# Differential attention as a stream of items over three pairs of banks, and a four-bank feed-forward

**Profile.** The page is one execution under the profiler, slowest core; times in us unless marked ns, Lnnn a source line. Parts: engine busy times, 40 slices in busy tenths (PEclk is TensorE's granted clock), DMA queues, the critical chain, the costliest instruction groups (busy, mean ns, idle before and its releaser), DMA issues.

```text
span 3198.8 us, 35405 instructions
## 1 busy us (share of the span) xinstructions
PE 2813.2 (88%) x12385; PEld 2210.5 (69%) x12385; DVE 1589.7 (50%) x1862; ACT 800.5 (25%) x1362; POOL 1526.3 (48%) x815
## 2 busy tenths in 40 slices
PE   5778889999988786899999886689999889889999
PEld 4466767787765464777786665568888666578887
DVE  4355548555543333657644454643334666463333
ACT  4232211100224343101112224321111465421011
POOL 3221136676543131567665443136666433256664
PEclk8898989999999797999999998789999999899999
DMA  4110016554211010365632221013333211123332
GB/s 109 40 40 26 26 59 191 171 157 145 86 58 54 20 52 28 124 184 164 190 92 79 70 69 46 26 53 99 93 97 99 66 50 49 34 85 93 98 96 76
DMA packets 439410, 271.63 MB, mean 85 GB/s; under 512 B 9738, under 2 KB 425364, under 8 KB 439316
## 3 DMA queue, kind: packets, MB, share of 16 engines
q1 hardware_dynamic: 435136, 266.37, 28.3%
q10 hardware_dynamic: 4180, 3.98, 0.4%
HBM read 268.22 MB, written 2.10 MB: 85 GB/s over the span
## 4 chain that ended last, share of the span: by engine, by line
PE 76%; DVE 12%; ACT 7%; issue 5%; ACTq 0%; DVEq 0%
PE ps L388 20%; PE ps L389 19%; PE ps L390 19%; PE pair L1076 3%; DVE tt L764 2%; DVE arena L499 2%; PE pair L1943 1%; DVE rb L615 1%; PE pair L1443 1%; PE ps L1623 1%; PE ps L1625 1%; PE ps L1624 1%; PE pair L1462 1%; PE pair L1670 1%; PE pair L809 1%
## 5 line engine op out<-in xcount | busy, mean ns | idle before, releaser
L356 POOL TENSOR_TENSOR w_lo<-w_raw,w_hi 128x1024 fp32r<-128x1024 f32 x404 | 995.5, 2464 | 1635.6 <-PE ps L390 1441.8
L388 PE MATMUL ps<-x_hi,w_hi 128*128 128x512 f32 x1776 | 734.6, 414 | 43.2 <-DVE x_lo L668 35.5
L389 PE MATMUL ps<-x_lo,w_hi 128*128 128x512 f32 x1776 | 708.5, 399 | 0.0
L390 PE MATMUL ps<-x_hi,w_lo 128*128 128x512 f32 x1776 | 708.4, 399 | 0.0
L350 POOL TENSOR_SCALAR w_hi<-w_raw 128x1024 fp32r<-128x1024 f32 x404 | 543.2, 1345 | 10.3 <-DMA w_raw<-in_w_in_e_dram 10.3
L388 PE MATMUL ps<-m_hi,w_hi 128*128 128x512 f32 x1280 | 506.9, 396 | 30.3 <-ACT sq L738 29.3
L390 PE MATMUL ps<-m_hi,w_lo 128*128 128x512 f32 x1280 | 503.0, 393 | 0.0
L389 PE MATMUL ps<-m_lo,w_hi 128*128 128x512 f32 x1280 | 502.8, 393 | 0.0
L388 PEld LDWEIGHTS ps<-x_hi,w_hi 128*128 128x128 f32 x1776 | 344.2, 194 | 152.7 <-issue 71.5
L390 PEld LDWEIGHTS ps<-x_hi,w_lo 128*128 128x128 f32 x1776 | 343.1, 193 | 75.5
L389 PEld LDWEIGHTS ps<-x_lo,w_hi 128*128 128x128 f32 x1776 | 345.1, 194 | 69.7 <-issue 5.3
(11 more groups left out here) (345 smaller groups left out, 2815.5 us busy)
## 6 DMA issues: line engine op xcount, KB each, us to landing
w_raw<-in_w_mlp_dram SPq DMA_DIRECT2D x128, 512.0 KB, 4.2
w_raw<-in_mlp_w_dram SPq DMA_DIRECT2D x128, 512.0 KB, 3.9
arena<-in_ada_w_dram SPq DMA_DIRECT2D x96, 512.0 KB, 4.5
w_raw<-in_w_in_ab_dram SPq DMA_DIRECT2D x28, 512.0 KB, 3.7
w_raw<-in_w_in_e_dram SPq DMA_DIRECT2D x24, 512.0 KB, 3.9
w_raw<-in_w_qkv_o_dram SPq DMA_DIRECT2D x24, 512.0 KB, 3.7
w_raw<-in_w_qkv_dram SPq DMA_DIRECT2D x24, 512.0 KB, 3.7
w_raw<-in_w_ple_gate_dram SPq DMA_DIRECT2D x16, 512.0 KB, 3.7
```

Source lines behind the costliest of these rows:

```text
L356: nc.gpsimd.tensor_tensor(w_lo[:, j, :, :], w_raw[:, j, :, :], w_hi[:, j, :, :].bitcast(F32), ALU.subtract).then_inc(w_ready, 1)
L388: nc.tensor.matmul(bank[:, :], w_hi[:, j, k, :], hi[:, k, :], start=(k == 0), stop=False)
L389: nc.tensor.matmul(bank[:, :], w_hi[:, j, k, :], lo[:, k, :], start=False, stop=False)
L390: last = nc.tensor.matmul(bank[:, :], w_lo[:, j, k, :], hi[:, k, :], start=False, stop=(k == ND - 1))
```

**Old kernel.**

- median of 3 runs: 3187.67 us (3187.23 to 3201.05)
- profiled execution: 3200.6 us, span 3198.8 us
- PE busy: 2813.2 us, 88% of the span
- DVE busy: 1589.7 us, 50%
- ACT busy: 800.5 us, 25%
- POOL busy: 1526.3 us, 48%
- attention, 1010 to 1273 us: PE busy 198.87 of 263 us, granted clock 0.82
- second feed-forward, 1300 to 1620 us: PE busy 296.52 of 320 us (1311 matmuls), granted clock 0.97
- stick-breaking attention, 2580 to 2780 us: PE busy 173.75 of 200 us, granted clock 0.91

**Reference program.**

```python
def diff_attention(qkv, q_gain, k_gain, lam_params, sub_gain, lam_init):
    ...
    q = rms_norm(q.reshape(bsz, seq, C_HEADS, 2, C_HEAD_DIM), q_gain) * (C_HEAD_DIM ** -0.5)
    k = rms_norm(k.reshape(bsz, seq, C_HEADS, 2, C_HEAD_DIM), k_gain)
    ...
    def attend(args):
        q_blk, blk = args
        qpos = blk * Q_BLOCK + jnp.arange(Q_BLOCK)
        dist = (qpos[:, None] - kpos[None, :]).astype(jnp.float32)
        logits = jnp.einsum('bqhrd,bkhrd->bhrqk', q_blk, k).astype(jnp.float32) - slopes * dist
        logits = jnp.where(dist >= 0, logits, -jnp.inf)
        probs = jax.nn.softmax(logits, axis=-1)
        attn = probs[:, :, 0] - lam * probs[:, :, 1]
        return jnp.einsum('bhqk,bkhe->bqhe', attn.astype(v.dtype), v)
    ...
    o = rms_norm(o, sub_gain) * (1.0 - lam_init)
...
        hn = rms_norm(h, ln_mlp[layer])
        h = h + jnp.square(jax.nn.relu(hn @ w_mlp1[layer])) @ w_mlp2[layer]
```

**Modification.** The attention becomes a stream of 32 items, one for each head and block, the longest block of a head first. The scores of an item go into one of three pairs of banks, three items ahead. Two further matmuls into the same banks, a scaled identity by a table of distances in fp32r, add slope and mask. DVE takes the maximum of both maps from the banks in one reduction, ScalarE takes the exponential from the banks, DVE combines the maps in place, and the transposed result goes back into the first bank of the pair; the values of a head are four matmuls over all its blocks. Projections, sums and roots of the next heads come from a class that the stick-breaking attention now shares. The feed-forward turns over four banks instead of two; DVE takes the ReLU from the bank, ScalarE squares and copies the high part. The modulation weights are loaded by ScalarE's queue, at a slightly different pace, with the second column sum later.

```diff
-        bank_free = [sem(f"bank_free{b}") for b in range(2)]
+        bank_free = [sem(f"bank_free{j}") for j in range(4)]
...
-            return bank_free[j % 2], 2 * q + j // 2 + 1
+            return bank_free[j], q + 1
...
-                if with_ada(i, quarter) and n >= 4:
-                    for m in ada_pieces_at(n - 4):
-                        ada_load_one(sp, i, quarter, m)
 
         def with_ada(i, quarter):
             return i < 2 and not isinstance(quarter, int)
 
         def ada_pieces_at(n):
 
-
-            return range(16 * n // 11, 16 * (n + 1) // 11) if n < 11 else range(0)
-
-        def ada_load_one(sp, layer, quarter, m):
+            if n < 8:
+                return range(n, n + 1)
+            return range(8 + 8 * (n - 8) // 6, 8 + 8 * (n - 7) // 6) if n < 14 else range(0)
+
+        def ada_load_one(queue, layer, quarter, m):
 
             part, k = divmod(m, ND)
 
-            sp.wait_ge(ada_read, 16 * quarter + (48 * layer + m + 1))
+            queue.wait_ge(ada_read, 16 * quarter + (48 * layer + m + 1))
             src = dram["ada_w_2"][layer][k * P:(k + 1) * P, bass.ds(quarter * 2 * D + part * D, D)]
-            sp.dma_start(ada_w[:, m % 4, :], src).then_inc(ada_load[m % 4], 16)
+            queue.dma_start(ada_w[:, m % 4, :], src).then_inc(ada_load[m % 4], 16)
...
-        def dense(pe, q, j, hi, lo, rhs_ready=None, ks=range(ND)):
+        def dense(pe, q, j, hi, lo, rhs_ready=None, ks=range(ND), wide=False):
 
 
             if ks[0] == 0:
                 pe.wait_ge(*ready(q, j))
-                if not (isinstance(q, int) and q == 0 and j < 2):
-                    pe.wait_ge(bank_free[j % 2], 2 * q + j // 2)
-            bank = ps[j % 2]
+                if j >= 2 and not wide:
+                    pe.wait_ge(bank_free[j - 2], q + 1)
+                elif not (isinstance(q, int) and q == 0):
+                    if j < 2:
+                        pe.wait_ge(bank_free[j + 2], q)
+                    if wide:
+                        pe.wait_ge(bank_free[j], q)
+            bank = ps[j] if wide else ps[j % 2]
...
-        mlp_act = Steps(sem("mlp_act"), [f"hi{n}" for n in range(8)])
-        mlp_dve = Steps(sem("mlp_dve"), sum(([f"square{n}", f"lo{n}"] for n in range(8)), []))
+        mlp_act = Steps(sem("mlp_act"), sum(([f"square{n}", f"hi{n}"] for n in range(8)), []))
+        mlp_dve = Steps(sem("mlp_dve"), [f"lo{n}" for n in range(8)])
         relu = sq
 
         def mlp_quarters(eng, i):
...
 
         def mlp_tensor(pe, i, norm_before):
             for u, q, quarter in mlp_quarters(pe, i):
-                dense_pair(pe, (q, 0), (q, 1), x_hi, x_lo, normed(norm_before))
+                dense_pair(pe, (q, 0), (q, 1), x_hi, x_lo, normed(norm_before), wide=True)
                 for n in range(2, 8):
-                    dense(pe, q + n // 4, n % 4, x_hi, x_lo)
-                dense_pair(pe, (q + 2, 0), (q + 2, 1), m_hi, m_lo, lambda k: mlp_dve.at(u, f"lo{k}"))
+                    dense(pe, q + n // 4, n % 4, x_hi, x_lo, wide=True)
+                dense_pair(pe, (q + 2, 0), (q + 2, 1), m_hi, m_lo, lambda k: mlp_dve.at(u, f"lo{k}"), wide=True)
                 for n in range(1, 8):
                     if n > 1:
-                        dense(pe, q + 2 + n // 4, n % 4, m_hi, m_lo)
-                    if with_ada(i, quarter) and n in (1, 4):
+                        dense(pe, q + 2 + n // 4, n % 4, m_hi, m_lo, wide=True)
+                    if with_ada(i, quarter) and n in (1, 6):
                         ada_sum(pe, i, quarter, n // 4)
 
         def mlp_scalar(act, i, next_norm):
             for u, q, quarter in mlp_quarters(act, i):
+                def ada_loads(n):
+                    if with_ada(i, quarter):
+                        for m in ada_pieces_at(n):
+                            ada_load_one(act, i, quarter, m)
+                ada_loads(0)
+                ada_loads(1)
                 for n in range(8):
-                    qq, j = q + n // 4, n % 4
-                    act.wait_ge(*done(qq, j))
-                    if n >= 2:
-                        act.wait_ge(*mlp_dve.at(u, f"square{n - 2}"))
-                    nc.scalar.activation(relu[:, n % 2, :], ps[j % 2][:, :], ACT.Relu).then_inc(bank_free[j % 2], 1)
-                    act.wait_ge(*mlp_dve.at(u, f"square{n}"))
+                    act.wait_ge(*freed(q + n // 4, n % 4))
+                    if n >= 3:
+                        act.wait_ge(*mlp_dve.at(u, f"lo{n - 3}"))
+                    nc.scalar.activation(tt[:, n % 3, :], relu[:, n % 2, :], ACT.Square).then_inc(*mlp_act(f"square{n}"))
+                    act.wait_ge(*mlp_act.at(u, f"square{n}"))
                     nc.scalar.activation(m_hi[:, n, :], tt[:, n % 3, :], ACT.Copy).then_inc(*mlp_act(f"hi{n}"))
+                    ada_loads(n + 2)
+                for n in range(10, 14):
+                    ada_loads(n)
             if next_norm is not None:
                 for n in range(8):
                     act.wait_ge(*freed(q + 2 + n // 4, n % 4))
...
                     if with_ada(i, quarter):
                         for m in ada_pieces_at(n):
                             ada_product(v, i, quarter, m)
-                for n in range(8):
-                    v.wait_ge(*freed(q + n // 4, n % 4))
-                    if n >= 3:
-                        v.wait_ge(*mlp_dve.at(u, f"lo{n - 3}"))
-                    nc.vector.tensor_tensor(tt[:, n % 3, :], relu[:, n % 2, :], relu[:, n % 2, :],
-                                            ALU.mult).then_inc(*mlp_dve(f"square{n}"))
+                def rest(n):
                     v.wait_ge(*mlp_act.at(u, f"hi{n}"))
                     nc.vector.tensor_tensor(m_lo[:, n, :], tt[:, n % 3, :], m_hi[:, n, :].bitcast(F32),
                                             ALU.subtract).then_inc(*mlp_dve(f"lo{n}"))
+                for n in range(8):
+                    v.wait_ge(*done(q + n // 4, n % 4))
+                    if n >= 2:
+                        v.wait_ge(*mlp_act.at(u, f"square{n - 2}"))
+                    nc.vector.tensor_scalar(relu[:, n % 2, :], ps[n % 4][:, :], 0.0, None, ALU.max
+                                            ).then_inc(bank_free[n % 4], 1)
+                    if n:
+                        rest(n - 1)
                     beside(n)
+                rest(7)
                 for n in range(8):
-                    add_chunk(v, q + 2 + n // 4, n % 4, n, gate_col(layer2, 1, n))
+                    add_chunk(v, q + 2 + n // 4, n % 4, n, gate_col(layer2, 1, n), wide=True)
...
+            def part(self, pe, x, w, ks):
+                if w >= 8:
+                    return
+                n = QKV_ORDER.index((x, w))
+                q, j = self.chunk(x, w)
+                if ks[0] == 0:
+                    pe.wait_ge(*ready(q, j))
+                    pe.wait_ge(*freed(*self.chunk(*QKV_ORDER[n - 1 if n > 2 else 0])))
+                for k in ks:
+                    nc.tensor.matmul(ps[0][:, :], w_hi[:, j, k, :], x_hi[:, k, :], start=(k == 0), stop=False)
+                    nc.tensor.matmul(ps[0][:, :], w_hi[:, j, k, :], x_lo[:, k, :], start=False, stop=False)
+                    last = nc.tensor.matmul(ps[0][:, :], w_lo[:, j, k, :], x_hi[:, k, :], start=False, stop=(k == ND - 1))
+                if ks[-1] == ND - 1:
+                    last.then_inc(mm_done, 1)
+
+            def parts(self, pe, u, i, half):
+
+                x, w, ks = ((("v", u, range(0, 4)), ("v", u, range(4, 8))),
+                            (("q", u + 2, range(0, 3)), ("q", u + 2, range(3, 6))),
+                            (("q", u + 2, range(6, 8)), ("k", u + 2, range(0, 3))),
+                            (("k", u + 2, range(3, 6)), ("k", u + 2, range(6, 8))))[i][half]
+                self.part(pe, x, w, ks)
...
+        def item(g):
+
+            u, i = divmod(g, NT)
+            b = NT - 1 - i
+            return u, i, b, (b + 1) * P
...
+        at_q, at_k = [take([T]) for _ in range(2)], [take([T]) for _ in range(2)]
+        at_v, at_nat = take([T]), take([T])
+        at_pr = [take([2, T]) for _ in range(2)]
+        at_w = take([NT, T])
+        at_bias, at_o, at_sq, at_rb, at_ln = take([T]), take([T]), take([T]), take([T]), take([T])
+        at_dist = sb("at_dist", [P, T], F32R)[:, :]
+        at_eyes = sb("at_eyes", [P, 2, P], F32R)
+        at_eye = [at_eyes[:, i, :] for i in range(2)]
+        at_small = take([4 * 8])
...
         def attn_tensor(pe):
+            f = at_front
+
+            def scores(g):
+                if g >= N_ITEMS:
+                    return
+                u, i, b, n = item(g)
+                if i == 0:
+                    pe.wait_ge(f.q_n, u + 1)
+                    pe.wait_ge(f.k_n, u + 1)
+                    pe.wait_ge(at_eyed, u + 1)
+                if g >= 3:
+                    pe.wait_ge(at_kept, g - 2)
+                for r in range(2):
+                    half = slice(64 * r, 64 * r + 64)
```

(246 more changed lines are left out.)

419 lines of the change are left out of this document (78 added, 341 removed).

**Estimate beforehand.** The prediction took TensorE to bound the kernel, often made to wait where the change acts. 3188 us less 63 (attention) less 24 (feed-forward) is 3101; it predicted 3100 us, between 3072 and 3135.

**After the run.** New time over old: 0.9655, so faster.

The kernel takes 3082.06 us (median of 4 runs, 3075.22 to 3084.7) against 3189.78 us before; the ratio is 0.9655, with a 95% interval of 0.9637 to 0.9673. The profiled execution took 3081.1 us, its span is 3079.3 us.

A forecast was written before the change was run, and what follows sets the result against it.

The forecast's parts named there:

- 63 us in the attention: First attention, reordered as a stream of items: about 53 us saved over seven head steps plus some 10 at head 0's front.
- 24 us in the feed-forwards: Feed-forwards: TensorE's 29.3 us wait for a bank should nearly go, saving 24 us; the last two keep their time.
- the attention's pace: First attention: heads 31 to 32 us apart instead of 39.1, like the second attention's 31.8; seven steps save about 53 us.
- The front of head 0: Start of the first attention: head 0's front, no longer alone in the pipeline, saves some 10 us.
- The average of 39.1 us a head before: First attention before: spacing of heads, 1276.6 less 1003.1 over seven steps, the base for the predicted saving.
- It takes DVE's additions and their waits off the loop: First attention: slope and mask move to two fp32r matmuls per item, costing TensorE 2 us a head at most.
- The smaller number of value matmuls: First attention: ten small value matmuls merge into four; no separate saving given.
- DVE was behind in the first two: Feed-forward: DVE's square (2.24 us), remainder and about one and a half modulation products (2.16) exceed a 5.4 us chunk.
- The waits of 29.3 us: Feed-forward: TensorE waited 29.3 us for a bank the late ReLU held; this should nearly go, 24 us.
- four banks: Feed-forward: with four banks and the square on ScalarE, DVE fits and TensorE's bank wait nearly goes, 24 us.

**Why the prediction was right, and where its steps were off.**

The main cause of the gain is slack in the differential attention: with three pairs of banks, scores run up to three items ahead and across heads, so that the chain of maximum, exponential and combination ends before TensorE needs it. The stage fell from 385.5 to 305.1 us. With two pairs, heads kept apart and the slope on DVE again, and the attention otherwise as after but for the place of one DVE operation, it took 372.2 us, which gives back 67 of the 80 us, and a head 37.65 us, the pace of the kernel before. With two pairs alone, and that operation moved, it took 333.3 us.

Another 14 us of the stage before lie at the border between its two runs of four heads: the kernel before with its heads in one run took 371.6 us there. That this is so close to 372.2 us is partly chance. TensorE is busy for 300.29 us of the stage there and for 286.81 us in the kernel without the slack, which has 24.0 us of waits that the first lacks, for the one bank that dense chunks go through since the change. So 67 and 14 do not prove that nothing else had a part.

- Forecast was 3100 us (3072 to 3135), from 63 us in the attention and 24 us in the feed-forwards. Measured were 3082 us, and by the traces 80 and 38 us. The direction and both places were right, both terms too small.
- The step that was off most is the attention's pace. It was copied from the stick-breaking attention, 31 to 32 us a head, and was to save 53 us over seven steps. Those steps fell from 273.5 to 177.6 us, 96 less: a steady head came out after 28.9 us, and the last two heads, with no query and key projections of later heads beside them, after 19.1 and 12.5. The stick-breaking attention stands some 30 us in waits of its own in its stage (20.3 us of them before its scores), so its pace was no floor; a steady head here is limited by TensorE's work, 28.2 us busy a head at a granted clock of 1.00.
- The front of head 0 was to save 10 us and went the other way. From the start of the stage to the low part of head 0's output it took 65.3 us before and takes 81.7 after, since the work of later heads now lies there too (TensorE busy for 52.98 us of it before, 76.22 after). So 80 for 63 us is two errors that in part cancel: 43 us more from the steps, 26 us less from the front.
- The average of 39.1 us a head before hid two kinds of head: some 37.6 us with dense chunks beside it, 33.6 us without, and one step of 56.4 us, head 4's, whose dense chunks ran alone first. The prediction credited only head 0's front. One run of heads was worth 14 us.
- "It takes DVE's additions and their waits off the loop": the waits went, but not because the additions did. With slope and mask back on DVE, and three pairs kept, the stage took 299.9 us, and a head 27.9 us instead of 28.9: the two matmuls that replaced the additions were a small loss.
- The smaller number of value matmuls was named as a part of the change. Ten of them instead of four cost 3 us in the whole stage, not more than stages move by. In the trace before, the eight instructions of the longest block took 2.08 us in head 3 at half the clock, and 1.16 us beside heads with dense work; the long figure is the clock's, not theirs.
- In the feed-forward the mechanism held in the main: DVE was behind in the first two. The size was off, 38 us for 24. The waits of 29.3 us went as a whole, and TensorE's own work shrank with them: its busy time fell from 371.89 to 365.34 us and from 370.15 to 364.14 us for the same matmuls, at a granted clock of 0.97 before and 0.98 after, some 12 us that were not in the sum. Against it stand 1.6 us of new waits in each stage.
- A part of the reason was off as well. The forecast had TensorE wait for a bank and DVE too full for its work. Before, eleven of sixteen modulation products fell in the first half of a quarter (a feed-forward runs in four quarters, of eight chunks that end in a ReLU and eight that use them), beside a square and a remainder, the low part by subtraction, for each chunk; after, eight do. DVE's timeline before, in the second feed-forward, one chunk and the next:

```profile
1369.20 0.76 DVE L767 TENSOR_TENSOR m_lo<-tt,m_hi 128x512 fp32r<-128x512 f32 x1 [0.70 <-ACT m_hi L740]
1369.88 4.61 DVE L499 SCALAR_TENSOR_TENSOR arena<-arena,small 128x1024 f32<-128x1024 f32 x2
1374.41 1.53 DVE L764 TENSOR_TENSOR tt<-sq 128x512 f32<-128x512 f32 x1
1376.63 0.69 DVE L767 TENSOR_TENSOR m_lo<-tt,m_hi 128x512 fp32r<-128x512 f32 x1 [0.69 <-ACT m_hi L740]
```

The same after:

```profile
1257.49 0.69 DVE L775 TENSOR_SCALAR sq<-ps 128x512 f32<-128x512 f32 x1 [0.31 <-PE ps L388]
1258.10 2.39 DVE L769 TENSOR_TENSOR m_lo<-tt,m_hi 128x512 fp32r<-128x512 f32 x1
1260.40 2.06 DVE L497 SCALAR_TENSOR_TENSOR arena<-arena,small 128x1024 f32<-128x1024 f32 x1
1262.93 0.69 DVE L775 TENSOR_SCALAR sq<-ps 128x512 f32<-128x512 f32 x1 [0.47 <-PE ps L388]
```

Before, with two products between them, a remainder followed the last one after 7.43 us (1376.63 less 1369.20), more than the 5.4 us of a chunk. Now one ReLU follows the other after 5.44 us, and DVE waits 0.47 us for TensorE: it is ahead. Over the whole stage DVE is as busy as before (239.53 us before, 241.51 after); what changed is where its work lies. Either cure is enough by itself. With the old loads and pace of the modulation weights alone put back the two stages took 372.8 and 372.0 us, with the ReLU back on ScalarE and the square on DVE alone 376.2 and 377.5 us, with both 388.0 and 395.0 us although four banks stayed; with two banks alone 376.0 and 376.7 us. The forecast's "four banks" had no part in it that these runs can show: with four banks and a late DVE, TensorE waited for the low part that its next products read, 14.0 us in the second feed-forward against 14.7 before.

The Trainium skill, page "Perfetto Trace Analysis", section "Optimizing Tensor Performance", advises independent groups of matmuls to rotate through different PSUM banks, so that emptying one overlaps the next. In the attention the trace agrees (two pairs for three cost 28 us); in the feed-forward two banks did as well as four. Once DVE kept up, no wait for a bank was left in these stages of the two-bank kernel: before a ReLU of 0.69 us DVE stood some 0.46 us idle, waiting for TensorE.

What stays open: of the 67 us, 28 go to the third pair alone; how the other 39 split between the heads kept apart and the slope on DVE, given two pairs, was not measured. The order of the blocks from the longest down and the place of the dense chunks were never put back, so their share is not known.

**What to carry to other kernels.**

An average per unit can mix kinds of unit; read the starts one by one and look for units that have no other work beside them that TensorE could do while it waits. Reverting a part alone shows only whether the rest has slack to cover it: here three parts cost 28, 7 and -5 us alone and 67 together, so what overlaps should be reverted together as well. A wait put down to a full bank can be an engine that is late for all it does; give it more banks and the wait stays, now for the operand that it has not written. Before the four banks are credited, look at which write ends as the wait ends.

**What the runs showed of the hardware.**

- DVE's slow operation moved with the order rather than with the operation. The square on DVE took 2.24 us on average and the remainder 0.86; with the square on ScalarE the remainder took 2.01, and when it also followed directly behind ScalarE's copy, instead of one chunk later, 1.02. The remainder at 1258.10 us began while GpSimd cut the weights. GpSimd's timeline after shows that cut:

```profile
1257.53 2.41 POOL L349 TENSOR_TENSOR w_lo<-w_raw,w_hi 128x1024 fp32r<-128x1024 f32 x1 [1.43 <-PE ps L388]
```

It ran from 1257.53 to 1259.94 us. In DVE's rows beside it, the ReLU from a bank kept its 0.69 us and the remainder, with two operands in SBUF, took 2.39 us instead of the 0.68 us that others took. The Trainium skill, page "SBUF — State Buffer", section "SBUF: two separate sides", says that a DVE operation with two SBUF inputs and a GpSimd operation that reads SBUF exclude each other for a whole instruction. The trace agrees: the remainder ended at 1260.49 us, 0.55 us after the cut, which is about the time that it takes alone.
- TensorE's granted clock was 0.50 through the 28 us of head 3 before, where it was busy for 14.21 us in short pieces between waits, and 1.00 in a head after, busy for 28.16 of 29 us. The same eight 128x128 matmuls took 2.08 us there and 1.16 us in a head with dense work. A stretch without other work is paid twice, in waits and in a matmul that takes longer.
